# Expert results of a routed kernel: weighted by row and added to x in DRAM by accumulating transfers

## The chip, the cores and the metric

One Trainium2 chip, one core. The metric is the device time of one execution in microseconds; the median of three runs is compared. A profile of one execution shows what each engine (TensorE or PE, VectorE or DVE, ScalarE or ACT, GpSimd or POOL, the sync engine SP) and the 16 DMA engines of the core did.

## What is computed

A trunk of two layers over 512 tokens of width 1024, in 32-bit floats. Layer 0 mixes tokens with a Mamba-2 scan, layer 1 with a sparse attention; each layer ends with a hierarchical mixture of experts, the part that matters here:

```python
g_prob = softmax(t @ w_group + b_group)                  # 4 groups
g_val, g_idx = top_k(g_prob, 1)
e_logits = (t @ w_expert + b_expert).reshape(-1, 4, 4)   # 4 experts in each group
in_group = take_along_axis(e_logits, g_idx[:, :, None], axis=1)[:, 0]
e_val, e_idx = top_k(in_group, 2)
e_w = softmax(e_val) * g_val
...
hid = silu(t @ w1[e]) * (t @ w3[e])                      # 1024 -> 256
x = x + gate_f * sum over the two experts of e_w * (hid @ w2[e])
```

Both experts of a token lie in the same group.

## The kernel before

Tokens are dealt to the 16 experts on the chip. A block is 128 rows, one token to a row. The first eight blocks (NP) are pairs: rows 0 to 63 belong to one expert, rows 64 to 127 to another, in the kernel before experts 2b and 2b + 1. What an expert has beyond 64 tokens goes to further blocks of one expert each; five of these (SURE) are always run, more only when the router fills them, and with these inputs it does not. So 13 blocks (RUNS) run in each layer, in the order of BLOCK_AT, which mixes pairs and further blocks. An expert's weights are 3 MB, a pair loads two experts, a further block one; they go into six slots, the first six before or during the router. SP loads a slot again (lines 478 to 486) when the product that read it is done.

The work on one block: POOL gathers its rows of the normed x from DRAM (`gather`, line 634: `xg[b % 2]` by the column of `idx`), PE transposes them, VectorE and ACT scale four of the eight chunks each into `xgT`, PE forms the up products with w1 and w3 (`up`, line 1003), ACT and VectorE form the gated hidden values, PE transposes them and forms the down product (`down`, line 1027), VectorE multiplies it with the gate vector (`result`, lines 1989 and 1990) into `yo[b % 2]`, and ACT stores the 128 rows to `y_dram` (line 1456). PE runs one block ahead: up of b, hidden turn of b - 1, row turn of b + 1, down of b - 1.

The router (from line 1881) leaves for each token its two slots (`sloti`), and the matrices R (row within the block, one-hot) and Bm (block, one-hot, times the token's number). Their product (line 978) is the token of every slot, zero where a slot is empty; line 1945 turns it into `idx`, whose arrival (`d_idx`) releases the gathers. While these gathers are out, PE runs filler products (`busy`), six behind the product.

When all blocks are stored, POOL gathers each token's two result rows back, eight transfers for four tiles of 128 tokens (line 659). VectorE adds them to x with the weights wc1 and wc2 (lines 2028 to 2030), tile by tile. In layer 0 the next norm follows (`square` on ACT, line 1243, first; then POOL, VectorE, PE), and SP loads the attention's weights behind two marks of `x_up`; in layer 1 SP stores each tile of x to the output (line 528). Queues that issue transfers: SP for weights and output, ACT for stores, POOL for indirect ones, which are issued in program order by each. `y_dram` beyond the pairs is filled from the input early in the Mamba scan (line 446, 7.9 MB from DRAM to DRAM), so that no row is read that was never written.

## Time and profile before

| | us |
|---|---|
| median of 3 runs | 1345.84 |
| lowest, highest | 1339.89, 1347.86 |
| span of the profiled execution | 1341.9 |
| PE busy in the span | 1215.1 |
| VectorE busy | 645.0 |
| ACT busy | 375.4 |
| POOL busy | 184.2 |

The span runs from the first to the last instruction of the one execution that the profile shows; the rows below count from its start. Layer 0's router and blocks run from about 585 to 780 us, layer 1's from about 1120 to 1315 us. In the rows a DMA share of 1 means that all 16 engines moved packets for the whole stretch. PE busy is modelled for pipelined products. A landing is the time from a transfer's issue to its completion. In the chain each piece is what released the next.

### The profile page before, as it was taken

The page shows a single profiled execution, that of the slowest core. Times are in us where ns is not written, and L with a number is a line of the kernel's source. Part 1 is how long each engine was busy: PE and PEld are TensorE (multiplying, and loading weights), DVE is VectorE, ACT ScalarE, POOL GpSimd, SP SyncE. Part 2 cuts the span into 40 slices and gives each one's busy share as a digit, 9 for nine tenths or more (in the row PEclk, how much of TensorE's full clock was granted, in tenths as well). Part 3 has the DMA queues.
Part 4 walks back from the last instruction along what each step waited for, and adds up shares of the span by engine and source line. Part 5 has one row for each costly group of instructions (what it writes and reads, how often), then busy time and mean ns, then how long its engine had stood idle before and what let it go on. Part 6 is the DMA issues. An engine that isn't in the chain of part 4 may idle for free.

```text
span 1341.9 us, 14825 instructions
## 1 busy us (share of the span) xinstructions
PE 1215.1 (91%) x4799; PEld 639.9 (48%) x4799; DVE 645.0 (48%) x1374; ACT 375.4 (28%) x953; POOL 184.2 (14%) x281
## 2 busy tenths in 40 slices
PE   4899999999999999988999939998899898899991
PEld 2456666666666554443344324433554444444430
DVE  1347677676676643463233251068754325222323
ACT  2224443443444320021111122113264532111110
POOL 1003222232222330001000020011200000100002
PEclk9899999999999999999999968999999999899996
DMA  9822884725715625757999866000460006899986
GB/s 348 288 72 65 326 277 134 242 95 163 242 66 193 240 89 201 298 226 294 420 421 421 364 206 227 0 0 1 93 221 0 1 1 265 347 416 421 421 353 221
DMA packets 100521, 291.16 MB, mean 217 GB/s; under 512 B 16800, under 2 KB 49872, under 8 KB 84192
## 3 DMA queue, kind: packets, MB, share of 16 engines
q1 hardware_dynamic: 79568, 241.46, 47.8%
q10 hardware_dynamic: 14832, 26.77, 5.8%
q0 software_dynamic: 6048, 22.02, 4.4%
q8 instruction: 38, 0.62, 0.2%
q14 instruction: 35, 0.29, 0.1%
HBM read 270.24 MB, written 27.85 MB: 222 GB/s over the span
## 4 chain that ended last, share of the span: by engine, by line
PE 55%; issue 13%; DVE 8%; DMA 8%; SPq 8%; ACT 3%; DVEq 3%; POOL 2%; ACTq 0%; POOLq 0%
PE bank L680 45%; DMA wts<-in_moe_w 5%; SPq L424 4%; PE bank L822 2%; SPq L396 2%; DVE work L1600 1%; ACT xn L1551 1%; PE bank L1154 1%; SPq L428 1%; DVE wts L1600 1%; DMA work<-slot_rows,work 1%; POOL work L670 1%; DVE xn L2121 1%; DMA work<-xn_rows,work 1%; SPq L402 1%
## 5 line engine op out<-in xcount | busy, mean ns | idle before, releaser
L680 PE MATMUL bank<-wts 128*128 128x512 f32 (+1 forms) x1312 | 460.2, 503 | 3.7 <-DVE work L1600 2.9
L680 PE MATMUL bank<-wts,work 128*128 128x512 f32 (+1 forms) x1088 | 382.3, 607 | 18.8 <-DVEq L1972 6.8
L680 PEld LDWEIGHTS bank<-wts 128*128 128x128 f32 x1312 | 244.6, 191 | 184.6 <-issue 166.8
L680 PEld LDWEIGHTS bank<-wts,work 128*128 128x128 f32 (+1 forms) x1088 | 149.7, 170 | 225.3 <-issue 209.9
L1600 DVE SCALAR_TENSOR_TENSOR work<-work,bank 128x256 f32<-128x256 f32 x58 | 24.4, 420 | 201.8 <-ACT work L1445 177.6
L1237 ACT ACTIVATE work<-bank 128x512 f32<-128x512 f32 (+1 forms) x120 | 62.7, 538 | 183.2 <-PE bank L680 132.2
L1600 DVE SCALAR_TENSOR_TENSOR work<-work 128x512 f32<-128x512 f32 (+5 forms) x129 | 94.9, 736 | 39.4 <-ACT work L1514 20.5
L680 PE MATMUL bank<-work 128*64 128x512 f32 (+2 forms) x336 | 102.4, 569 | 4.8 <-DVEq L1943 3.1
L1600 DVE SCALAR_TENSOR_TENSOR wts<-wts,cond 128x1024 f32<-128x1024 f32 x68 | 87.9, 1292 | 4.1
L1445 ACT ACTIVATE work<-bank 128x256 f32<-128x256 f32 x26 | 10.0, 384 | 238.5 <-PE bank L680 238.5
L638 POOL DMA_INDIRECT work<-xn_rows,work x26 | 24.8, 954 | 269.9 <-PE bank L990 219.9
L1436 ACT ACTIVATE work<-bank,modcol,acol 128x128 f32<-128x128 f32 x104 | 39.2, 457 | 49.5 <-PE bank L990 49.5
L680 PEld LDWEIGHTS bank<-work 128*64 128x64 f32 (+1 forms) x336 | 34.5, 148 | 35.3 <-issue 27.2
L602 POOL TENSOR_TENSOR work<-work 128x256 f32<-128x256 f32 x32 | 27.8, 868 | 169.0 <-DVE work L1799 125.4
L1989 DVE TENSOR_TENSOR work<-bank,work 128x512 f32<-128x512 f32 x26 | 18.0, 692 | 61.4 <-PE bank L680 61.4
L1551 ACT ACTIVATE xn<-xn,work 128x128 f32<-128x128 f32 (+3 forms) x64 | 35.1, 550 | 37.7 <-DVE work L2125 37.7
L2121 DVE CUSTOM_DVE_ANT_0 xn<-bank,work 128x128 f32<-128x128 f32 (+3 forms) x64 | 27.8, 488 | 35.7 <-PE bank L1154 35.6
L1243 ACT ACTIVATE xn<-x_res 128x1024 f32<-128x1024 f32 x16 | 16.8, 1052 | 97.3 <-DVE x_res L1848 66.9
L564 POOL TENSOR_TENSOR rstd<-ssq,expo 128x1 f32<-128x1 f32 x16 | 9.1, 568 | 250.2 <-ACT ssq L1247 250.2
L680 PE MATMUL bank<-xn,work 128*64 128x512 f32 x96 | 42.2, 592 | 1.2 <-DMA work<-in_moe_w 1.2
L1355 ACT ACTIVATE work<-work 128x128 f32<-128x128 f32 x128 | 40.4, 387 | 1.5 <-DMA work<-running_sums 1.5
L1377 ACT ACTIVATE work<-work 128x256 f32<-128x256 f32 x32 | 13.3, 417 | 89.4 <-POOL work L604 89.4
(212 smaller groups left out, 1304.2 us busy)
## 6 DMA issues: line engine op xcount, KB each, us to landing
wts<-in_moe_w SPq DMA_DIRECT2D x90, 1024.0 KB, 22.6
wts<-in_ada_w SPq DMA_DIRECT2D x10, 4096.0 KB, 13.5
work<-in_moe_w SPq DMA_DIRECT2D x24, 1024.0 KB, 27.6
wts<-in_ssd_w_in SPq DMA_DIRECT2D x16, 1024.0 KB, 10.6
slot_rows<-work ACTq DMA_DIRECT2D x26, 512.0 KB
xn<-in_moe_w SPq DMA_DIRECT2D x12, 1024.0 KB, 17.9
wts<-in_ssd_w_in SPq DMA_DIRECT2D x16, 512.0 KB, 14.1
work<-running_sums ACTq DMA_DIRECT2D x32, 256.0 KB, 4.1
```

The lines of the kernel that those rows point to most:

```text
L396: sp.dma_start(gw[par][:, :, dst:dst + n], w_in[:, :, bass.DynSlice(g * n + col, n)]).then_inc(s, 16)
L424: sp.dma_start(w13[s][:, i], src).then_inc(sem(f"exp13_{s}.{l}"), 16)
L602: pool.tensor_tensor(yb, yb, skip, ALU.add)
L638: pool.indirect_dma_start(xg[b % 2], None, xn_dram[l], bass.IndirectOffsetOnAxis(ap=idx[:, BLOCK_AT[b]:BLOCK_AT[b] + 1], axis=0)).then_inc ...
L680: return pe.matmul(out, lhsT, rhs, start=(k == 0), stop=(k == n - 1))
L822: last = pe.matmul(bank[6][:, h * HD:(h + 1) * HD], wmat[:, h, :], xdt[:, h * HD:(h + 1) * HD], start=True, stop=True)
L1237: return act.activation(out, in_, ACT.Copy)
L1355: act.activation(sums[j % 2][:, h, :], sums[j % 2][:, h, :], ACT.Relu, bias=gacs[par][:, j, h:h + 1], scale=-1.0)
L1436: act.activation(xgT[par][:, 4 + k, :], bank[1][:, k * P:(k + 1) * P], ACT.Identity, bias=modcol[:, 3 * i, 4 + k:5 + k], scale=acol[:, i, ...
L1551: act.activation(Sm[u % 2][:, i, 0:w], Sm[u % 2][:, i, 0:w], ACT.Exp, bias=nmx[:, kv, i:i + 1], accum_out=rsum[:, tt % 2, 4 * kv + i:4 * k ...
L1600: return dve.scalar_tensor_tensor(out=out, in0=a, scalar=s, in1=b, op0=op0, op1=op1)
L2121: dve.tensor_tensor_reduce(out=Sm[u % 2][:, i, 0:w], in0=bank[i][:, 0:w], in1=sel[:, tt, 0:w], scale=HD ** -0.5, scalar=-3e38, op0=ALU.add ...
```

## The change

Per layer a DRAM tensor `acc_dram` of 1280 rows takes the place of `y_dram`. ACT writes x into its rows 512 to 1023 behind the router's second exponential (`acc_set`). Token numbers start at 512, so an empty slot still shows as zero; from the product VectorE makes `idx` (the row to gather) and `back` (the row to add to, for an empty slot one of the 256 rows at the end). A second product of R with Bm, now holding the weights, gives `wsl`, the weight of each row; `result` multiplies with it. R moves from `xg[0]` to `yo[1]`. The ACT stores and the eight gathers are gone. POOL instead issues for each block an indirect transfer with `compute_op=ALU.add` from `yo` to `acc_dram`, each behind the landing of the one before; the gathers of the first four blocks go ahead of these, and then the gather of b + 3 goes just before the scatter of b. A pair takes experts e and e + 4, of two groups, so that a token stands at most once in any one transfer. At the end of layer 0 SP reloads x from `acc_dram` in four tiles, each with its own mark for ACT's square, and starts the attention's loads without the marks of `x_up`; VectorE's norm steps follow as the plain sequence. At the end of layer 1 SP copies the four tiles from `acc_dram` to the output, DRAM to DRAM. The early fill shrinks to 256 rows for each layer. Two more small matters: marks are renumbered, and of the six filler products four remain, one before and three behind the second product.

```diff
 SURE = 5
+PAIRS = tuple((e, e + EG) for e in range(EG)) + tuple((e, e + EG) for e in range(2 * EG, 3 * EG))
 RUNS = NP + SURE
...
         xn_dram = [nc.dram_tensor(f"xn_rows{l}", (SEQ, D), F32, kind="Internal").ap() for l in range(2)]
-        y_dram = nc.dram_tensor("slot_rows", (NB * P, D), F32, kind="Internal").ap()
+        acc_dram = [nc.dram_tensor(f"summed_rows{l}", (2 * SEQ + 2 * P, D), F32, kind="Internal").ap() for l in range(2)]
 
...
         rowi = mv(2, NT, dt=I32)
-        R = xg[0].rearrange("p (n r) -> p n r", n=8)
+        R = yo[1].rearrange("p (n r) -> p n r", n=8)
         Bm = mv(8, NB)
         idx = mv(NB, dt=I32)
+        back = mv(NB, dt=I32)
+        wsl, unused = mv(NB), mv(NB)
         ovt = mv(OVER, NE)
...
 
-                    for n in range(0, OVER * P, SEQ):
-                        rows = min(SEQ, OVER * P - n)
-                        sp.dma_start(y_dram[NP * P + n:NP * P + n + rows, :], t["x"][0, 0:rows, :]).then_inc(sem("rows_set"), 16)
+                    for l in range(2):
+                        sp.dma_start(acc_dram[l][2 * SEQ:, :], t["x"][0, 0:2 * P, :]).then_inc(sem("rows_set"), 16)
 
...
             load_wo(7)
-            load_expert(0, 2, 2)
-            load_w2(0, 2, 2)
-            for e in range(2):
-                sp.wait_ge(sem("pe_wo"), 3 + e)
-                load_expert(0, e, e)
-                load_w2(0, e, e)
+
+            def load_first(l, s):
+                load_expert(l, PAIRS[s // 2][s % 2], s)
+                load_w2(l, PAIRS[s // 2][s % 2], s)
+
+            load_first(0, 2)
+            for s in range(2):
+                sp.wait_ge(sem("pe_wo"), 3 + s)
+                load_first(0, s)
 
             def moe_loads(l):
-                sp.wait_ge(sem(f"x_up.{1 + 2 * l}"), count(f"x_up.{1 + 2 * l}", NT))
-                load_expert(l, 5, 5)
-                load_w2(l, 5, 5)
+                sp.wait_ge(sem(f"x_up.{1 + l}"), count(f"x_up.{1 + l}", NT))
+                load_first(l, 5)
                 sp.wait_ge(sem(f"xn_stored.{l}"), count(f"xn_stored.{l}", 16))
                 sp.wait_ge(sem(f"n_tr.{1 + 2 * l}"), count(f"n_tr.{1 + 2 * l}", KD))
-                load_expert(l, 4, 4)
-                load_w2(l, 4, 4)
+                load_first(l, 4)
                 sp.wait_ge(sem(f"pe_rt.{l}"), count(f"pe_rt.{l}", 1))
                 sp.wait_ge(sem(f"gath{l}_0"), 16)
-                load_expert(l, 3, 3)
-                load_w2(l, 3, 3)
+                load_first(l, 3)
                 filling = overflow(sp, l)
...
                     if b < NP:
-                        return 2 * b + side
+                        return PAIRS[b][side]
                     return sp.value_load(ovi[0:1, b - NP:b - NP + 1], min_val=0, max_val=NE - 1)
...
 
+            sp.wait_ge(sem("acc_done.0"), count("acc_done.0", 1))
+            for tt in range(NT):
+                sp.dma_start(x[:, tt], acc_dram[0][SEQ + tt * P:SEQ + (tt + 1) * P, :]).then_inc(sem(f"x_back_{tt}"), 16)
             sp.wait_ge(sem("d_fin"), 1)
             sp.dma_start(wiw, dsa_in[:, :, OFF_WI + IH - 32:OFF_WI + IH]).then_inc(sem("wqi_in"), 16)
-            sp.wait_ge(sem("x_up.2"), count("x_up.2", 2))
             for i in range(2):
...
                 sp.dma_start(qkw[i * HD:(i + 1) * HD, 1:2], t["dsa_k_norm"].rearrange("o (d a) -> d (o a)", a=1)).then_inc(sem("wqi_in"), 16)
-            sp.wait_ge(sem("x_up.2"), count("x_up.2", 3))
             sp.dma_start(wqi, dsa_in[:, :, OFF_QI:OFF_QI + 512]).then_inc(sem("wkv_in"), 16)
...
             sp.wait_ge(sem("pe_qkv"), NT + 2)
-            for e in range(2):
-                load_expert(1, e, e)
-                load_w2(1, e, e)
+            for s in range(2):
+                load_first(1, s)
             sp.wait_ge(sem("pe_xo"), 2 * NT)
-            load_expert(1, 2, 2)
-            load_w2(1, 2, 2)
+            load_first(1, 2)
             moe_loads(1)
+            sp.wait_ge(sem("acc_done.1"), count("acc_done.1", 1))
             for i in range(NT):
-                sp.wait_ge(sem("x_up.4"), count("x_up.4", i + 1))
-                sp.dma_start(t["out"][0, i * P:(i + 1) * P, :], x[:, i, :]).then_inc(sem("out_stored"), 16)
+                sp.dma_start(t["out"][0, i * P:(i + 1) * P, :], acc_dram[1][SEQ + i * P:SEQ + (i + 1) * P, :]).then_inc(sem("out_stored"), 16)
             sp.wait_ge(sem("out_stored"), 16 * NT)
...
             pool.iota(iota_b[:], pattern=[[P, NB]], base=0, channel_multiplier=0, allow_small_or_imprecise_dtypes=True)
-            pool.iota(row64[:], pattern=[[HALF, NE]], base=0, channel_multiplier=0, allow_small_or_imprecise_dtypes=True)
-            pool.iota(over_base[:], pattern=[[-HALF, NE]], base=NP * P - HALF, channel_multiplier=0, allow_small_or_imprecise_dtypes=True)
-            pool.iota(tokid[:], pattern=[[P, NT]], base=0, channel_multiplier=1, allow_small_or_imprecise_dtypes=True)
+            pool.iota(row64[:], pattern=[[EG * P, 2], [HALF, 2], [P, EG]], base=0, channel_multiplier=0, allow_small_or_imprecise_dtypes=True)
+            pool.iota(over_base[:], pattern=[[-EG * P, 2], [-HALF, 2], [-P, EG]], base=NP * P - HALF, channel_multiplier=0, allow_small_or_imprecise_dtypes=True)
+            pool.iota(tokid[:], pattern=[[P, NT]], base=SEQ, channel_multiplier=1, allow_small_or_imprecise_dtypes=True)
             pool.iota(pref[:], pattern=[[0, NT], [-1, 4]], base=4, channel_multiplier=0, allow_small_or_imprecise_dtypes=True)
...
                                             ).then_inc(sem(f"gath{l}_{b % 2}"), 16)
-                for b in range(RUNS):
+                def landed(b):
+
+                    pool.wait_ge(sem(f"y_stored_{b % 2}.{l}"), count(f"y_stored_{b % 2}.{l}", 16 * (b // 2 + 1)))
+
+                def scatter(b):
+
+                    pool.wait_ge(sem(f"d_yo.{l}"), count(f"d_yo.{l}", b + 1))
+                    if b > 0:
+                        landed(b - 1)
+                    pool.indirect_dma_start(acc_dram[l], bass.IndirectOffsetOnAxis(ap=back[:, BLOCK_AT[b]:BLOCK_AT[b] + 1], axis=0),
+                                            yo[b % 2], None, compute_op=ALU.add).then_inc(sem(f"y_stored_{b % 2}.{l}"), 16)
+
+                for b in range(min(4, RUNS)):
                     gather(b)
+                pool.wait_ge(sem(f"acc_set.{l}"), count(f"acc_set.{l}", 16))
+                for b in range(RUNS - 1):
+                    if b > 0 and b + 3 < RUNS:
+                        gather(b + 3)
+                    scatter(b)
                 filling = overflow(pool, l)
+                with filled(pool, filling, SURE):
+                    gather(RUNS)
+                with filled(pool, filling, SURE + 1):
+                    gather(RUNS + 1)
+                scatter(RUNS - 1)
+                landed(RUNS - 1)
                 for first_ob in range(SURE, OVER, 5):
-                    with pool.If(filling > first_ob):
-                        for b in range(NP + first_ob, NP + first_ob + 5):
-                            with pool.If(filling > b - NP):
-                                gather(b)
-
-                for first_ob in range(SURE, OVER, 5):
-                    with pool.If(filling > first_ob):
-                        for b in range(NP + first_ob, NP + first_ob + 5):
-                            with pool.If(filling > b - NP):
-                                pool.wait_ge(sem(f"y_stored_{b % 2}.{l}"), count(f"y_stored_{b % 2}.{l}", 16 * (b // 2 + 1)))
-                for i in range(2):
-                    pool.wait_ge(sem(f"y_stored_{i}.{l}"), count(f"y_stored_{i}.{l}", 16 * len(range(i, RUNS, 2))))
-                for tt in range(NT):
-                    for c in range(2):
-                        pool.indirect_dma_start(yg[tt][c], None, y_dram,
-                                                bass.IndirectOffsetOnAxis(ap=sloti[:, c, tt:tt + 1], axis=0)
-                                                ).then_inc(sem(f"yg_{tt}.{l}"), 16)
-                return filling
+                    with filled(pool, filling, first_ob):
+                        for ob in range(first_ob, first_ob + 5):
+                            with filled(pool, filling, ob):
+                                if ob < OVER - 2:
+                                    with filled(pool, filling, ob + 2):
+                                        gather(NP + ob + 2)
+                                scatter(NP + ob)
+                                landed(NP + ob)
+                pool.sem_inc(sem(f"acc_done.{l}"), 1)
 
...
 
-                busy(6)
+                busy(1)
+                pe.wait_ge(sem(f"d_wsl.{l}"), count(f"d_wsl.{l}", 1))
+                for n in range(8):
+                    last = mm(bank[5][:, P:P + NB], R[:, n, :], Bm[:, n, :], n, 8)
+                last.then_inc(sem(f"pe_wsl.{l}"), 1)
+                busy(3)
                 pe.wait_ge(sem(f"d_idx.{l}"), count(f"d_idx.{l}", 1))
...
 
-                if i > 0:
-                    act.wait_ge(sem("x_up"), (i - 1) * NT + tt + 1)
+                if i == 2:
+                    act.wait_ge(sem(f"x_back_{tt}"), count(f"x_back_{tt}", 16))
+                elif i > 0:
+                    act.wait_ge(sem("x_up"), i // 2 * NT + tt + 1)
                 act.activation(xn[:, tt], x[:, tt], ACT.Square, accum_out=ssq[:, i, tt:tt + 1])
...
                 act.activation(g2, g2, ACT.Exp).then_inc(sem(f"a_r.{l}"), 1)
+                act.dma_start(acc_dram[l][SEQ:2 * SEQ, :].rearrange("(t p) d -> p t d", p=P), x[:]).then_inc(sem(f"acc_set.{l}"), 16)
 
...
                     copy(hidT.rearrange("p a b -> p (a b)"), bank[4][:, 0:2 * P]).then_inc(sem(f"a_ht.{l}"), 1)
-
-                def result(b):
-
-                    act.wait_ge(sem(f"d_yo.{l}"), count(f"d_yo.{l}", b + 1))
-                    act.dma_start(y_dram[BLOCK_AT[b] * P:(BLOCK_AT[b] + 1) * P, :], yo[b % 2]).then_inc(sem(f"y_stored_{b % 2}.{l}"), 16)
 
...
                 dve.drain().then_inc(sem(f"d_r.{l}"), 1)
+
+                dve.wait_ge(sem(f"a_r.{l}"), count(f"a_r.{l}", 2))
+                red(g1, gsh, ALU.add)
+                ts_(g3, g2, 1.0, None, ALU.add)
+                tt_(g1, g1, g3, ALU.mult)
+                dve.reciprocal(g1, g1)
+                dve.drain()
+                ts_(wc1, g1, 0.5, None, ALU.mult)
+                tt_(wc2, wc1, g2, ALU.mult)
+
                 dve.wait_ge(sem(f"pe_idx.{l}"), count(f"pe_idx.{l}", 1))
-                dve.tensor_copy(idx, bank[6][:, 0:NB]).then_inc(sem(f"d_idx.{l}"), 1)
+                dve.tensor_scalar(idx, bank[6][:, 0:NB], -float(SEQ), 0.0, ALU.add, ALU.max)
+                dve.tensor_scalar(unused, bank[6][:, 0:NB], 0.0, 2.0, ALU.is_equal, ALU.mult)
+                dve.drain()
+                stt(back, unused, tokid[:, 0:1], bank[6][:, 0:NB], ALU.mult, ALU.add).then_inc(sem(f"d_idx.{l}"), 1)
+                for c, wc in ((0, wc1), (1, wc2)):
+                    some = Bm[:, c * NT:(c + 1) * NT]
+                    ins = stt(some, some, 0.0, bc(wc, NB), ALU.is_gt, ALU.mult)
+                ins.then_inc(sem(f"d_wsl.{l}"), 1)
 
...
                 gate(i, (2, 3), gatebc)
-
-                dve.wait_ge(sem(f"a_r.{l}"), count(f"a_r.{l}", 2))
-                red(g1, gsh, ALU.add)
-                ts_(g3, g2, 1.0, None, ALU.add)
-                tt_(g1, g1, g3, ALU.mult)
-                dve.reciprocal(g1, g1)
-                dve.drain()
-                ts_(wc1, g1, 0.5, None, ALU.mult)
-                tt_(wc2, wc1, g2, ALU.mult)
+                dve.wait_ge(sem(f"pe_wsl.{l}"), count(f"pe_wsl.{l}", 1))
+                dve.tensor_copy(wsl, bank[5][:, P:P + NB])
+                dve.drain()
 
...
                         dve.wait_ge(sem(f"y_stored_{par}.{l}"), count(f"y_stored_{par}.{l}", 16 * (b // 2)))
-                    dve.tensor_tensor(yo[par][:, 0:512], bank[6][:], gatebc[:, 0:512], ALU.mult)
-                    dve.tensor_tensor(yo[par][:, 512:], bank[7][:], gatebc[:, 512:], ALU.mult)
+                    w = wsl[:, BLOCK_AT[b]:BLOCK_AT[b] + 1]
+                    stt(yo[par][:, 0:512], bank[6][:], w, gatebc[:, 0:512], ALU.mult, ALU.mult)
+                    stt(yo[par][:, 512:], bank[7][:], w, gatebc[:, 512:], ALU.mult, ALU.mult)
                     dve.drain().then_inc(sem(f"d_yo.{l}"), 1)
...
 
-                for tt in range(NT):
-                    dve.wait_ge(sem(f"yg_{tt}.{l}"), count(f"yg_{tt}.{l}", 32))
-                    stt(x[:, tt], yg[tt][0], wc1[:, tt:tt + 1], x[:, tt], ALU.mult, ALU.add)
-                    dve.drain()
-                    stt(x[:, tt], yg[tt][1], wc2[:, tt:tt + 1], x[:, tt], ALU.mult, ALU.add
-                        ).then_inc(sem(f"x_up.{2 + 2 * l}"), 1)
-                    if l == 0 and tt > 0:
-                        scaled(2, tt - 1)
-                    if l == 0 and tt > 1:
-                        tile_out(2, tt - 2)
-
             moe(0)
...
 
+            scaled(2, 0)
+            scaled(2, 1)
+            tile_out(2, 0)
+            scaled(2, 2)
+            tile_out(2, 1)
             scaled(2, 3)
```

## Rows read from the trace of the kernel before

**Rows 1.** Busy time by stretch, both expert stages: length, engines, PE clock, DMA share, GB/s.

```profile
640.00:700.00 60.00, 60.00 (x248) 25.79 (x245) 18.31 (x42) 11.16 (x30) 4.70 (x5) 1.00 1.01 420
...
730.00:760.00 30.00, 26.91 (x108) 11.52 (x107) 9.54 (x23) 5.88 (x16) 0.94 (x1) 1.00 1.02 422
...
1175.00:1230.00 55.00, 55.00 (x233) 23.00 (x230) 14.93 (x34) 9.19 (x25) 3.76 (x4) 1.00 1.02 419
```

**Rows 2.** Timeline, end of the first expert stage: start, duration, instruction, [idle before, releaser].

```profile
758.78 0.33 ACTq L1456 DMA_DIRECT2D slot_rows<-work  x1
...
760.01 8.70 PE L680 MATMUL bank<-wts,work 128*64 128x512 f32 x32 [2.62 <-DMA wts<-in_moe_w]
...
774.71 5.43 ACTq L1456 DMA_DIRECT2D slot_rows<-work  x2
```

**Rows 3.** Chain that ended last, 720 to 830 us: start, duration, what.

```profile
730.17 29.70 DMA wts<-in_moe_w
...
774.77 3.67 PE bank L680 x16
...
779.82 3.90 DMA slot_rows<-work
...
787.71 6.10 DMA work<-slot_rows,work
...
804.43 1.06 ACT xn L1243
```

**Rows 4.** Chain, 560 to 640 us: first gather of the first expert stage.

```profile
608.31 0.19 DVE work L1945
...
609.39 4.69 DMA work<-xn_rows,work
```

**Rows 5.** The same view in finer stretches, before and behind the saturated part.

```profile
595.00:600.00 5.00, 3.89 (x13) 1.83 (x12) 3.62 (x22) 0.20 (x1) 0.00 (x0) 1.00 0.68 221
...
605.00:610.00 5.00, 3.69 (x21) 2.74 (x22) 2.50 (x10) 0.00 (x0) 0.61 (x1) 1.00 0.42 174
...
765.00:770.00 5.00, 4.53 (x21) 1.70 (x18) 0.76 (x2) 0.77 (x2) 0.00 (x0) 1.00 0.39 163
```

**Rows 6.** Chain, 1290 to 1342 us: end of the kernel.

```profile
1310.71 3.67 PE bank L680 x16
...
1315.75 3.07 DMA slot_rows<-work
...
1328.00 8.19 DMA work<-slot_rows,work
...
1337.57 1.28 DVE x_res L1600
```

**Rows 7.** DMA queues between 600 and 770 us: packets, MB, share of 16 engines.

```profile
q1 hardware_dynamic: 7320, 53.28, 75.8%
q0 software_dynamic: 1872, 6.82, 10.6%
q10 hardware_dynamic: 1584, 5.77, 8.3%
```

**Rows 8.** Gathers of line 638 between 640 and 760 us, and their landing.

```profile
L638 POOL DMA_INDIRECT work<-xn_rows,work x8: 939/940/940, 648.8 to 730.2; - x8
...
DMA to landing us min/median/max: 8.4/8.9/10.0
```

**Rows 9.** Stores of line 1456, 600 to 790 us: count, ns, first and last start.

```profile
L1456 ACTq DMA_DIRECT2D slot_rows<-work x13: 324/326/346, 641.7 to 779.8; - x13
```

**Rows 10.** Chain, 1100 to 1160 us: first gather of the second expert stage.

```profile
1143.22 6.37 DMA work<-xn_rows,work
```

**Rows 11.** Stretch behind the DRAM to DRAM copies of line 446, same view.

```profile
142.00:146.00 4.00, 4.00 (x19) 2.90 (x18) 1.46 (x4) 1.81 (x6) 2.55 (x7) 1.00 1.02 421
```

**Rows 12.** Output stores, line 528: landing.

```profile
DMA to landing us min/median/max: 2.6/4.7/7.1
```

**Rows 13.** Timeline, 800 to 806 us: evictions of one token tile on ScalarE.

```profile
801.15 1.49 ACT L1256 ACTIVATE wts<-bank,modcol,acol 128x128 f32<-128x128 f32 x4
```

More of the change, by code:

```diff
@@ L125, in count @@
             elif use:
-                value = value + (int(use) - (base == "x_up")) * PER_USE[base]
+                value = value + (int(use) - (base == "x_up")) * PER_USE[base] + SECOND_LIFE.get(base, (base, 0))[1]
+            else:
+                value = value + SECOND_LIFE.get(base, (base, 0))[1]
             return value + (base in CREDIT)
@@ L272, in build @@
         yo = [mv(D) for _ in range(2)]
-        yg = [[slot[4][:, (2 * i + c) * D:(2 * i + c + 1) * D] for c in range(2)] for i in range(2)] + [
-            xg, [v.rearrange("p k t -> p (k t)") for v in xgT]]
         gatebc = mv(D)
@@ L1466, in moe @@
                         turned(b + 1)
-                        result(b - 1)
                 hidden_turned(RUNS - 1)
-                result(RUNS - 2)
                 filling = overflow(act, l)
@@ L1476, in moe @@
                     turned(RUNS + 1)
-                result(RUNS - 1)
                 for first_ob in range(SURE, OVER, 5):
@@ L1489, in moe @@
                                         turned(NP + ob + 2)
-                                result(NP + ob)
             load_router(act, 0)
@@ L2148, in output @@
                 if hh == 1:
-                    ins.then_inc(sem("x_up.3"), 1)
+                    ins.then_inc(sem("x_up.2"), 1)
                 dve.drain()
```

24 lines of the change are left out of this document (12 added, 12 removed).

## The prediction

> **What bounds the kernel now.** I read the expert stages first, because every edit but one lies in them. The busy time by stretch shows two resources full at once from 640 us on: TensorE is busy for the whole of 640 to 700 us, and the 16 DMA engines stand at a share of 1.01 to 1.02 and 420 GB/s up to 760 us; the second expert stage looks the same [rows 1]. Two full engines need a third view to say which of them ends last. The timeline gives it: at 760.01 TensorE starts the last block's first product after 2.62 us of waiting for an expert weight, and behind that it waits for no weight [rows 2]. The chain says how deep the backlog is: that weight was issued at 730.17 and took 29.70 us to land [rows 3], although a transfer of half its size lands within 5 us on a quiet queue (4.69 us, [rows 4]). So DMA sets the moment at which the last block can start, by a small margin, and the margin is what the change works on. From 765 us on DMA falls quiet [rows 5] and a purely serial tail follows [rows 3, 6]: last product, store, eight gathers one behind the other on GpSimd, two additions per token tile on VectorE, then the next norm or the store of the output.
>
> The DMA queues of 600 to 770 us give the price of a transfer in time of all 16 engines. q10 holds ACT's 11 stores of 0.52 MB: 8.3% of 170 us is 14.1 us, 1.28 us each. q0 holds the 13 gathers: 10.6% is 18.0 us, 1.39 us each [rows 7]. These are prices of throughput; the latency of one gather is 4.69 us when the queues are fairly quiet and 8.9 us in the full stage [rows 4, 8].
>
> **The change, part by part.**
>
> (1) Stores become accumulating scatters. Each of the 26 stores of 0.52 MB becomes an indirect transfer which reads the block's 128 rows from SBUF, reads the same number of rows from DRAM and writes their sums. The trace has no accumulating transfer, so I bound it. From below: it costs the engines what the store costs, 1.28 us, if the second read is free; extra 0. From above: each of the three streams (two reads, one write) takes its own turn, 1.28 + 2 x 1.39, extra 2.8 us. I take the store and one gather-like read, extra 1.4 us, since in the rows a transfer with one read and one write costs about 1.3 us, whichever way it goes, and here exactly one read is added. How many count? The stores start from 641.7 to 779.8 us [rows 9], the eleventh at 758.78, just before the weight that ends the wait lands [rows 2, 3]. So ten lie ahead of it, each in a stretch where the engines are full [rows 1]: 10 x 1.4 = 14 us. TensorE already waits there, so nothing covers this: the last block starts 14 us later. Two stages: +28 us. The second stage has the same share of 1.02 [rows 1].
>
> The Trainium skill, "Collectives: The Full Stack", section "Stop ④ — SDMA + CCE", describes an add inside a DMA as read-read-write, with the add itself free. No run here shows its rate yet. By that page the extra would be one read, and the sum stays as it is; a reading in which the add costs nothing at all would strike the 28 us.
>
> (2) Setting the sums. ACT now writes x (2.1 MB) to DRAM once per layer, right behind the second exponential of the router. At the rate of q10 [rows 7] that is 5.1 us of all engines. In the first stage the engines are idle for 1.6 us of 595 to 600 and 2.9 us of 605 to 610 [rows 5], and more behind; so most of it is absorbed. What it can hold up is the first gather. Bounds: 0, or the difference between the first gather of the two stages, 6.37 - 4.69 = 1.7 us, the second having had a load beside it [rows 4, 10]. I take 1 us per stage.
>
> (3) Router. Between the rank product and the release of the gathers stands one conversion of 0.19 us [rows 4]. Now there are three small operations in a row, with a drain: +0.5 us per stage. The row weights themselves (the seven small operations moved up, two masks, one copy, and 8 narrow products on TensorE) run while VectorE waits for the rank product and while TensorE waits the 4.69 us for the first gather, in place of 2 of the 6 filler products; if that cover were gone they would cost about 2 us. Parts 2 and 3 together: +3 us.
>
> (4) Weighting per block. Two tensor-tensor products per block become two scalar-tensor-tensor products of the same shape. VectorE is busy for 18.31 of 60 us there [rows 1]: nothing. ACT loses 26 issues, and POOL gains them; a gather's issue is 0.94 us [rows 8] and the block takes (758.78 - 641.7)/10 = 11.7 us [rows 2, 9], so POOL has room.
>
> (5) Order on POOL. Each scatter waits until the one before has landed, and the gather of block b+4 now stands behind scatter b. From the end of the down product of b to the transposes of b+4 lie about 19 us (two block periods of 11.7 less one down product of 3.67 and its turns [rows 3]); the gather goes out some 3.6 us into that (1.4 us from the product's end to the result [rows 3], then two issues of 0.94 us and their gaps [rows 8]), so it may take 15 us instead of its 8.9 [rows 8]. With a scatter ahead of it on the same queue it should just fit: nothing, and the rival below otherwise. Which experts form a pair changes neither the number of loads nor of products: nothing. The initial DRAM to DRAM copies shrink from 7.9 to 2.1 MB in a stretch where TensorE is busy without a gap [rows 11]: nothing.
>
> (6) First tail. Before: the results of the last two blocks, 11 and 12 counted from 0, are ready at 774.7 and 779.8 [rows 2, 3]; store 3.90, gathers, additions; the last of the four tiles enters the norm at 804.43. After: scatter 11 goes out at 774.8, scatter 12 only when that has landed. A quiet scatter: 4.69 for a gather, 1.4 for the second read and 0.4 for its turnaround, 6.5 us (bounds 4.7 and 8.9). So 781.3, then 788.0. The reload of x, four tiles: the shortest landing of such a tile is 2.6 [rows 12] and the last store took 3.07 [rows 6]; I take 3.1, first tile at 791.3. Then ACT takes three squares of 1.06 plus 0.5 [rows 3], one tile's evictions 1.49 [rows 13], and the fourth square starts at about 798: 6 us earlier than 804.43. The loads of the next stage's weights, which stood behind x_up, move forward too. -6 us.
>
> (7) Second tail. Before: 1310.71, then the end at 1341.9, over a last addition at 1337.57 and a store [rows 6, 12]. After: scatter 11 from 1310.7 to 1317.2, scatter 12 from 1317.4 to 1323.9, then four DRAM to DRAM copies. Such copies run in the full stretch of [rows 11] at 421 GB/s, so 2.1 MB take 5.0 us, plus 2.6: end at 1331.7. -10 us (if such a copy ran at half the rate, -5).
>
> Sum: +28 + 3 - 6 - 10 = +15 us. Against the profiled span, 1341.9 + 15 = 1356.9. The median of the runs, 1345.84, stands 4 us above that span; I carry that over: **1361 us**.
>
> **The rivals.**
>
> A, the accumulate is free for the engines. The write side or the latency is what its price is, and the second read vanishes in it. For it: a store costs less engine time than a gather [rows 7]. Against it: every engine is full, so an added read must take somebody's slot. The 28 us go: 3 - 6 - 10 = -13, 1333 us; with a quiet landing of 4.7 as well (-1.8 for each of four scatters), 1326 us. This is the side of faster. It decides once the extra per scatter is below 0.65 us, where 20 x extra equals the 13 us of gain.
>
> B, the accumulate costs all three streams. Extra 2.8 us: 56 + 3 - 16 = +43, 1389 us; with landings of 8.9 in the tails 10 us more, 1399 us.
>
> C, the chain of scatters becomes the bound. A gather takes 4.2 us longer in the full stage than on the quieter queue [rows 4, 8]; a scatter with two reads may meet that delay twice, 6.5 + 2 x 4.2 = 15 us, and it must land before the next is issued. The block period is 11.7 us, 13.1 with part 1. From 13.1 us on the chain decides; at 15 us it costs 12 x (15 - 11.7) = 40 us a stage instead of 14, so 1361 + 52 = 1413 us. For it: the landing of the gathers. Against it: slower blocks mean fewer weights in flight, which shortens the landing, so the full price is unlikely. A gather that comes late behind its scatter has the same sign. The Trainium skill, "DMA: Bandwidth & Descriptors", section "Rules for kernel authors", says that an accumulating DMA beside another access of the same bytes loses writes and must wait for the earlier one's semaphore. No run here shows that; by it the chain stands, as the code has it, and the sum includes it either way.
>
> **How the numbers follow.** Forecast (extra of 0.7 to 2 us) 0.45; A 0.20; B 0.20; C 0.15. The likeliest one's own range is 1346 to 1375. The range of all: 1331 to 1398, which leaves about 0.08 below (the better half of A) and 0.12 above (most of C). About 1% (13.5 us) is what a measurement of this kernel can tell from no change: faster means below 1332.4, slower above 1359.3. Faster: 0.10, half of A. Same: the other half of A and 0.18 of the forecast, 0.28. Slower: 0.62.
>
> **What would show it.** Right: the q0 queue takes roughly 13 x (1.39 + 2.7) us of engine time per stage; TensorE waits for a weight of the last block, or of several late blocks together, for about 16 us instead of 2.62; scatters land 6 to 7 us apart in the tails; the fourth square starts 23 us, not 29.7 us, behind the result of the last block but one. Wrong: no added wait for weights (A); POOL waiting for landed scatters in the middle of the stage, and VectorE or TensorE behind it (C); TensorE waiting for gathers (part 5). The forecast falls first with the engine time of one accumulating scatter, which is worth 20 us for each microsecond.

## The result: 1360.7 us, 15 us slower

| | kernel before | changed kernel |
|---|---|---|
| median of the runs | 1345.32 us (1339.89 to 1347.86) | 1360.68 us (1356.21 to 1363.90) |
| ratio | | 1.0126, 95% interval 1.0095 to 1.0157 |
| span of the profiled execution, granted clock | 1341.9 us, 0.964 | 1362.2 us, 0.954 |

The forecast was 1361.0 in 1331 to 1398, slower. The two medians by themselves divide to 1.0114, inside the interval; 1360.7 lies 1.4 us above the forecast's own mark for slower, 1359.3. The two profiled spans differ by 20.3 us and the medians by 15.4. The difference between these two is this: in code that both kernels share, the norm ahead of the first expert stage starts at 570.6 us before and at 574.8 after. In the eleven profiles of this study it starts at 570.6 to 571.8 in four (before, e2, e5, e7) and at 574.4 to 575.0 in seven (after, e1, e3, e4, e6, e8, e9), in variants of both kernels. Two stretches account for it. Between 39 and 95 us the profile of after loses 3.6 us, and between 453 and 495 us another 1.7; it was 1.0 us ahead at 39. In both stretches its granted clock is the lower one. By stretch, before and then after (us, busy PE, PEld, DVE, ACT, POOL, PEclk, DMA share, GB/s):

```profile
80.00:90.00 10.00, 7.11 (x32) 5.63 (x31) 7.25 (x11) 4.86 (x9) 0.00 (x0) 1.00 0.22 60
```

```profile
80.00:90.00 10.00, 8.04 (x31) 6.47 (x30) 6.23 (x9) 4.23 (x8) 0.00 (x0) 0.83 0.17 60
```

```profile
460.00:500.00 40.00, 37.57 (x141) 20.30 (x140) 22.64 (x38) 10.95 (x32) 13.50 (x15) 1.00 0.36 133
```

```profile
460.00:500.00 40.00, 37.57 (x122) 19.47 (x120) 20.99 (x35) 10.33 (x30) 12.90 (x14) 0.96 0.38 148
```

Of the two it is the first that parts the eleven profiles: from 80 to 90 us the clock is 1.00 in the four early ones and 0.83 in the seven late ones. From 460 to 500 us it is 1.00 in before and e5 alone, and 0.96 in the other nine, e2 and e7 among them. What makes the clock fall in one execution and not in another is not shown. So 4.2 of the 20.3 us are not the change's, and about 16 are.

**Where they went.** Points that both traces have, in us. "Landed" is the issue of the expert load that waits for the first gather; blocks are counted from 0.

| stretch | before | after | difference | forecast |
|---|---|---|---|---|
| norm to first gather landed, stage one | 43.6 | 45.9 | +2.4 | +1.5 |
| landed to the rows of block 12, stage one | 138.6 | 150.8 | +12.2 | +14 |
| first product of block 12 to the next stage's first product | 54.5 | 49.25 | -5.25 | -6 |
| norm to first gather landed, stage two | 35.3 | 37.15 | +1.9 | +1.5 |
| landed to the rows of block 12, stage two | 139.0 | 150.65 | +11.6 | +14 |
| first product of block 12 to the end | 45.9 | 38.0 | -7.9 | -10 |

With +1.1 in what lies between, these give +16.0.

**The stage.** First and last of the same three stretches as [rows 1], after:

```profile
640.00:700.00 60.00, 60.00 (x259) 25.20 (x256) 17.66 (x40) 11.15 (x30) 12.85 (x10) 1.00 1.02 383
...
730.00:760.00 30.00, 25.14 (x92) 10.60 (x91) 7.07 (x16) 4.14 (x13) 5.13 (x4) 0.89 1.02 388
...
1190.00:1245.00 55.00, 55.00 (x234) 22.87 (x232) 15.88 (x36) 9.46 (x26) 12.85 (x10) 1.00 1.02 384
```

The DMA share is 1.02 as before, but the same full engines now count 383 to 388 GB/s instead of 420, since a byte that is accumulated is counted once and takes longer. TensorE has gone from 26.9 to 25.1 of 30 us in the second stretch, and its clock to 0.89. The three waits for weights in the timeline (start, duration, instruction, [idle before, releaser]), after; before had one of 2.62 [rows 2]:

```profile
720.90 8.68 PE L694 MATMUL bank<-wts,work 128*64 128x512 f32 x32 [3.45 <-DMA wts<-in_moe_w]
750.79 1.09 PE L694 MATMUL bank<-xn,work 128*64 128x512 f32 x1 [4.86 <-DMA work<-in_moe_w]
779.24 1.12 PE L694 MATMUL bank<-wts,work 128*64 128x512 f32 x2 [3.02 <-DMA wts<-in_moe_w]
```

The queues between 600 and 770 us as in [rows 7], after, and below it the landing of the ten scatters issued from 649.8 to 766.4 us:

```profile
q1 hardware_dynamic: 6618, 48.25, 69.2%
q0 software_dynamic: 3168, 11.54, 24.3%
q10 hardware_dynamic: 663, 2.58, 3.7%
```

```profile
L650 POOL DMA_INDIRECT summed_rows<-work x10: 1569/1580/1622, 649.8 to 766.4; - x10
...
DMA to landing us min/median/max: 10.1/10.3/10.9
```

q0 took 24.3% of 170 us, 41.3 us. Its 11.54 MB are 13 gathers and 9 scatters of 0.52 MB. The gathers at their old 1.39 us are 18.0; the scatters have 23.3, **2.59 us each, 1.31 more than the store's 1.28**.

**The tails.** Chain of what ended last, after, in the first tail and then at the end of the kernel:

```profile
794.13 6.17 DMA summed_rows<-work
...
801.05 7.12 DMA summed_rows<-work
...
808.86 0.34 SPq L502
...
819.38 9.07 DMA wts<-in_dsa_w_in
...
828.49 6.54 PE bank L694 x9
```

```profile
1339.32 6.04 DMA summed_rows<-work
...
1346.10 1.55 POOL summed_rows L650
```

The result of block 11 leaves at 794.13, that of block 12 at 801.05 once the first has landed, and x is reloaded from 808.86. The answers to [rows 3] are these: the fourth square (ACT) starts at 818.58, 24.4 us behind block 11's result instead of 29.7 (forecast 23). At the end the kernel needs 22.9 us from that result instead of 31.2 [rows 6].

### The profile page after: what moved, and what is told of

It is laid out like the page before. It is cut to its first block, busy times and chain, and to the rows that moved or that the text cites. A ratio compares the mean times of both kernels' runs of the same rounds, so it can differ in the third digit from the quotient of the medians.

```text
span 1362.2 us, 14877 instructions
## 1 busy us (share of the span) xinstructions
PE 1230.7 (90%) x4823; PEld 651.0 (48%) x4823; DVE 629.8 (46%) x1368; ACT 375.1 (28%) x953; POOL 209.8 (15%) x291
## 4 chain that ended last, share of the span: by engine, by line
PE 67%; DMA 10%; SPq 7%; DVE 6%; ACT 3%; issue 2%; DVEq 2%; ACTq 0%; POOL 0%; POOLq 0%
PE bank L694 53%; DMA work<-in_moe_w 6%; DMA summed_rows<-work 3%; PE bank L836 2%; PE bank L970 2%; SPq L426 2%; SPq L430 2%; PE bank L1122 1%; SPq L398 1%; DVE work L1613 1%; ACT xn L1564 1%; DVE wts L1613 1%; PE bank L1173 1%; DVE xn L2140 1%; PE bank L1004 1%
## 5 line engine op out<-in xcount | busy, mean ns | idle before, releaser
L694 PE MATMUL bank<-wts 128*128 128x512 f32 (+1 forms) x1312 | 466.8, 508 | 5.4 <-DVE work L1613 2.9
L694 PEld LDWEIGHTS bank<-wts 128*128 128x128 f32 x1312 | 247.7, 193 | 189.6 <-issue 169.1
L1613 DVE SCALAR_TENSOR_TENSOR work<-work,bank 128x256 f32<-128x256 f32 x58 | 24.3, 420 | 221.4 <-ACT work L1467 195.5
L694 PE MATMUL bank<-work 128*64 128x512 f32 (+2 forms) x368 | 113.5, 564 | 4.8 <-DVEq L1956 3.1
L1613 DVE SCALAR_TENSOR_TENSOR work<-work 128x512 f32<-128x512 f32 (+6 forms) x133 | 95.7, 722 | 42.0 <-ACT work L1527 21.4
L1256 ACT ACTIVATE work<-bank 128x512 f32<-128x512 f32 (+1 forms) x120 | 62.8, 538 | 187.3 <-PE bank L694 139.0
L650 POOL DMA_INDIRECT summed_rows<-work x26 | 41.0, 1578 | 270.9 <-DVEq L2016 260.3
L1613 DVE SCALAR_TENSOR_TENSOR work<-bank,work 128x512 f32<-128x512 f32 x52 | 36.6, 747 | 61.6 <-PE bank L694 61.6
L694 PEld LDWEIGHTS bank<-work 128*64 128x64 f32 (+1 forms) x368 | 42.5, 166 | 36.3 <-issue 26.6
L694 PE MATMUL bank<-xn,work 128*64 128x512 f32 x96 | 46.8, 645 | 9.8 <-DMA work<-in_moe_w 9.8
L1564 ACT ACTIVATE xn<-xn,work 128x128 f32<-128x128 f32 (+3 forms) x64 | 35.1, 550 | 36.9 <-DVE work L2144 36.9
L970 PE MATMUL bank<-ones,ident 128*128 128x512 f32 x68 | 40.1, 744 | 0.0
```

Source lines behind the costliest of these rows:

```text
L650: pool.indirect_dma_start(acc_dram[l], bass.IndirectOffsetOnAxis(ap=back[:, BLOCK_AT[b]:BLOCK_AT[b] + 1], axis=0), yo[b % 2], None, comput ...
L694: return pe.matmul(out, lhsT, rhs, start=(k == 0), stop=(k == n - 1))
L970: pe.matmul(bank[b][:].rearrange("p (a q) -> p a q", q=P), ident[:], rep(ones[:], 4), start=True, stop=True)
L1256: return act.activation(out, in_, ACT.Copy)
L1564: act.activation(Sm[u % 2][:, i, 0:w], Sm[u % 2][:, i, 0:w], ACT.Exp, bias=nmx[:, kv, i:i + 1], accum_out=rsum[:, tt % 2, 4 * kv + i:4 * k ...
L1613: return dve.scalar_tensor_tensor(out=out, in0=a, scalar=s, in1=b, op0=op0, op1=op1)
```

## The experiments

Theory T is the forecast's: the DMA engines are full, so the added read of each accumulating scatter delays the late blocks' weights. Its main rivals are C, in which the chain of scatters that wait for each other sets the pace, and A, in which the accumulate costs the engines nothing. Besides the medians I compare three intervals: landed to the rows of block 12 in stage one and in stage two, and from the norm before stage one to the rows of block 12 in stage two, which has both stages, both routers and the first tail in it.

| run | median us | ratio (95%) | stage one | stage two | norm to block 12 of stage two |
|---|---|---|---|---|---|
| before | 1345.3 | 1 | 138.6 | 139.0 | 718.1 |
| after | 1360.7 | 1.0126 | 150.8 | 150.65 | 742.3 |
| e1 plain scatter | 1357.3 | 1.0082 (1.0049 to 1.0114) | 138.5 | 137.25 | 712.2 |
| e2 before, stored twice | 1367.6 | 1.0172 (1.0152 to 1.0193) | 151.3 | 152.1 | 742.7 |
| e3 before, x written too | 1346.8 | 1.0012 (0.9991 to 1.0034) | 138.2 | 139.9 | 718.2 |
| e4 own rows, no chain | 1387.2 | 1.0317 (1.0295 to 1.0340) | 151.9 | 150.1 | 739.0 |
| e5 after, empty rows skipped | 1352.5 | 1.0071 (1.0047 to 1.0095) | 147.9 | 147.8 | 735.8 |
| e6 before, empty rows skipped | 1336.0 | 0.9936 (0.9913 to 0.9958) | 137.2 | 137.1 | 708.9 |
| e7 x written later | 1363.3 | 1.0154 (1.0117 to 1.0191) | 154.2 | 152.9 | 743.1 |
| e8 pairs alone | 1345.5 | 1.0005 (0.9983 to 1.0027) | 138.8 | 138.9 | 718.6 |
| e9 no fillers | 1364.0 | 1.0147 (1.0113 to 1.0180) | 152.2 | 151.05 | 743.4 |

**e1, the scatter without its add.**

```diff
-                                            yo[b % 2], None, compute_op=ALU.add)
+                                            yo[b % 2], None)
```

> The changed kernel, except that the 26 scatters overwrite their rows and add nothing (so the experts' sum is left out: a row keeps the last block's result). Chain, order on POOL, rows and bytes written stay. Theory T (the second read of each accumulating transfer takes time of DMA engines that are full; ten lie ahead of the last weight of a stage, 1.3 us each): the stretch from the first up product to the last block's up product falls from 153.6 us to about 143, the wait for the last weights from 4.9 + 3.0 us to about 3, in all about 1361 - 2 x 10.5 = 1340 us. Theory C (the scatters one behind the other, each waited for, hold the stage): a landing gets shorter by 1 or 2 us only, the chain stays, 1356 us or more.

The values that reach the second layer are other ones, and its router fills one block more, the rows of which come 30.4 us behind those of block 12. The same holds for e4. So their medians say nothing, and I compare up to block 12 of the second stage, where the work is the same. There e1 stands at 712.2 us against 742.3: the add is worth 30 us up to there. Its queues between 600 and 770 us:

```profile
q1 hardware_dynamic: 7181, 52.35, 74.8%
q0 software_dynamic: 3333, 12.15, 18.1%
```

```profile
L650 POOL DMA_INDIRECT summed_rows<-work x11: 976/978/1001, 649.5 to 765.3; - x11
...
DMA to landing us min/median/max: 8.5/8.6/9.6
```

18.1% is 30.8 us; less 18.0 for the gathers, 12.7 us are left for the 10.2 scatters in 5.33 MB: 1.25 us each. An indirect transfer costs what the store costs, and it is the add that takes it from 1.25 to 2.59. The chain of waits on POOL is still in e1 and costs nothing. It is also the measure of rival A: with a free add the kernel would stand 5.9 us ahead of before at block 12 (718.1 to 712.2), and with the second tail's -7.9 some 14 us ahead at the end, where A had worked out -13.

**e2, before with every result stored twice** (the second time to rows that nobody reads).

```diff
+                    act.dma_start(spare[BLOCK_AT[b] * P:(BLOCK_AT[b] + 1) * P, :], yo[b % 2]).then_inc(sem(f"y_stored_{b % 2}.{l}"), 16)
```

> The kernel before, with each block's result stored a second time to rows that nobody reads: one more 0.52 MB transfer for each block, no chain, no scatter. T: ten of them lie ahead of the last weight, 10 x 1.28 = 12.8 us a stage, and TensorE waits some 15 us for weights in place of 2.6; with about 1.3 us more at each tail 1345 + 25.6 + 2.6 = 1373 us. C or any theory in which the bytes are hidden: 1345 to 1349 us.

Plain stores of 1.28 us on another queue, no chain, no gather moved: both stages grow by 12.7 and 13.1 us, as much as in the changed kernel, and TensorE waits for weights in the same three blocks:

```profile
717.37 8.79 PE L681 MATMUL bank<-wts,work 128*64 128x512 f32 x32 [4.74 <-DMA wts<-in_moe_w]
747.07 1.09 PE L681 MATMUL bank<-xn,work 128*64 128x512 f32 x1 [4.58 <-DMA work<-in_moe_w]
774.38 6.19 PE L681 MATMUL bank<-wts,work 128*64 128x512 f32 x27 [1.38 <-DMA wts<-in_moe_w]
```

Expected were 28 us in all, measured 23 (1367.6 against 1344.5). What matters is time of the engines, not who takes it. This is the plainest sight of T.

**e3, before with x written to DRAM as the changed kernel does it**, right behind the router's second exponential.

```diff
+                act.dma_start(set_dram[l].rearrange("(t p) d -> p t d", p=P), x[:]).then_inc(sem("sums_stored"), 16)
```

> The kernel before, with x written to DRAM behind the router's second exponential as in the changed kernel, and read by nobody. T: the write (2.1 MB, 5.1 us of all engines) fills idle time and holds up the first gather by about 2 us a stage, 1347 to 1351 us. Rival R (what the router stage lost comes from the added operations on VectorE and the second narrow product, not from the write): 1345 us, first gather lands in 4.7 us as before.

1346.8, and 718.2 against 718.1 us at block 12. The write is absorbed. The forecast's 1 us per stage for it is not to be told from nothing.

**e4, no chain, no accumulating into common rows:** each block's scatter adds into rows of its own, and none waits for the one before.

```diff
-                stt(back, unused, tokid[:, 0:1], bank[6][:, 0:NB], ALU.mult, ALU.add)
+                stt(back, iota_b[:], tokid[:, 0:1], iota_b[:], ALU.add, ALU.bypass)
-                    if b > 0:
-                        landed(b - 1)
```

> The changed kernel, except that each block adds to 128 rows of its own, so that no scatter waits for the landing of another (the experts' sum does not reach x: it is left out). More rows are filled from the input early, beside the scan. T: DMA work is the same, so the stage keeps its length; in each tail scatter 12 goes out about 2 us earlier, 1361 - 4 = 1357 us. C: the stage falls back by most of its 10 us, 1337 to 1343 us.

Stage one 151.9, stage two 150.1: with the chain gone the stages are as long as with it, and the scatters take 1574/1582/1622 ns to issue and 10.2/10.3/10.9 us to land. Rival C is refuted, and so is a theory in which rows that meet in DRAM cost the time. Only the first tail gains, 2.5 us from block 12's first product to the reload of x (27.1 instead of 29.6), since the scatter of block 12 is issued 5.2 us behind that of block 11 instead of 6.9.

**e5 and e6, the empty rows of the blocks skipped in the gathers** (38% of 13 x 128 rows; they fetched row 0), in the changed kernel and in the kernel before. The lines are e6's; in e5, where token numbers start at 512, the bound is 2 * SEQ - 1.

```diff
+                                            bounds_check=SEQ - 1, oob_is_err=False
```

> The changed kernel; the gathers leave out the empty rows of the blocks (38% of 13 x 128) instead of fetching row 0 for them. Everything is computed as before. Theory T (the DMA engines are full, and each microsecond of them that ten blocks cost delays the late blocks by as much): 10 gathers x 0.38 x 1.39 = 5.3 us less per stage; the rows of the last block are transposed 143.4 instead of 148.7 us behind those of the first; total about 1350. Rival S (a skipped row takes its turn on the queue like another, or the gathers are not what the weights compete with): 148.7, total about 1361.

> The kernel before with the same: its gathers leave out the empty rows. T: before stands only 2.2 us per stage above what TensorE alone needs (138.5 against the 136.3 us of the run with plain scatters), so 5.3 us of relief take 2.2 us per stage, 136.3 us from the first to the last block's rows, and total about 1340. Rival S: no change, 1344.5.

q0 in e6, where it has the 13 gathers alone, between 600 and 770 us:

```profile
q0 software_dynamic: 1872, 4.20, 6.9%
```

11.7 instead of 18.0 us: 0.90 instead of 1.39 us a gather. The packets are as many as in [rows 7], the bytes fewer. Rival S (a skipped row takes its turn as before) is refuted in both. In the first stage of e6 TensorE is the only bound left and waits for no weight any more; in the second a wait of 1.59 us is left for the last block, and was 2.63 before. The same stretches as in [rows 1]:

```profile
640.00:700.00 60.00, 60.00 (x261) 25.59 (x258) 17.39 (x41) 11.84 (x32) 4.95 (x5) 1.00 1.01 419
730.00:760.00 30.00, 30.00 (x120) 13.72 (x120) 8.94 (x22) 6.59 (x18) 0.99 (x1) 1.00 1.01 421
```

With 1336.0 us, 0.64% below the kernel before (1344.1 in the same runs), **e6 is the fastest kernel of the study**: its two stages take 137.2 and 137.1 us. That is 1.4 and 1.9 us less than before. In the first stage another 4.6 us follow, since block 12 no longer waits for its weight and its products no longer slow down behind that wait: from its rows to the fourth square of the next norm it is 47.1 us (757.31 to 804.40) and was 51.7 (752.75 to 804.43). The DMA share is still 1.01, so it alone doesn't say who is late. In e5 the relief of 4.9 us (10 gathers x 0.49) shortens the stages by only 2.9 and 2.8. The waits of SyncE say where the rest went, in after and then in e5, 615 to 770 us:

```profile
SPq L477 <- PE bank L694: 18.7, 4, 9.7
SPq L426 <- PE bank L694: 18.5, 3, 7.1
...
SPq L430 <- PE bank L694: 6.1, 2, 3.1
```

```profile
SPq L478 <- PE bank L696: 24.7, 5, 10.2
SPq L426 <- PE bank L696: 23.3, 5, 7.1
...
SPq L430 <- PE bank L696: 8.2, 3, 3.1
```

Loads wait for TensorE to free their buffer: 56.2 us in e5 against 43.3. Part of what the queues save is saved while no load may be issued yet (over the 10 us that begin 4.3 us behind the landing of the first gather, the DMA share falls from 0.71 to 0.65), and helps nobody.

**e7, x written into the sums behind the first block's eviction** instead of beside the first gather (one line of ACT moved).

> The changed kernel; the store of x into the sums is issued behind the eviction of the first block's rows, no longer beside the first gather. T: the first gather no longer shares the engines with 2.1 MB, so its rows come about 1.6 us sooner in each stage (7.05 to 5.5, 8.6 to 7.0), but 5.1 us of transfer now lie in the full stretch and delay the late blocks: 148.7 to about 153, total about 1367. Rival U (there is room for that store in the first blocks too, as in the run where the kernel before wrote x out and stayed within 2 us): the late blocks are not later, total about 1357.

The first gather lands 4.55 and 5.36 us behind its issue instead of 4.94 and 7.12, so part of what the stages grow in the table, 3.4 and 2.3 us, is only their earlier beginning. From the rows of block 0 to those of block 12, the count in which the expectation is put, the first stage takes 151.6 us instead of 148.7 and the second 149.6 instead of 149.1. T expected 153 in the first, rival U no change: the 5.1 us of transfer cost 2.9 and 0.5 us, which lies between the two and decides for neither. The rows of block 0 come no sooner: 7.15 us behind the gather's issue, not the 5.5 expected. The landing wasn't what they waited for; TensorE's fillers ran until then, as in the changed kernel. The total, 1363.3, cannot be told from 1360.7 by the intervals.

**e8, the pairs alone.** The kernel before, with experts e and e + 4 as a pair.

> The kernel before with the experts of two groups paired and nothing else: same number of loads, products, gathers and stores. Both theories: no change, 1344.5 within 3. If it is over 1350, a part of what the change cost lies in the pairing, and the price put on the accumulating transfers is too high.

No change: 1345.5.

**e9, the changed kernel without the fillers behind the row weights' products.**

```diff
                 last.then_inc(sem(f"pe_wsl.{l}"), 1)
-                busy(3)
```

> The changed kernel without the three filler products behind the products of the row weights. In the changed kernel the first gather has landed at 620.76 us (the loads that wait for it are issued then), but TensorE transposes its rows only at 622.87, because the fillers ahead of them in the program run until then at the low clock; 1.5 us are lost in the same way in the second stage. Theory T (the late blocks wait for weights, and what counts is the time from the landing of the first gather, 150.8 us until the last block's rows): the first block starts about 2 us sooner, or its products run at the lower clock for want of fillers, and neither matters: total 1361 within 2. Rival V (the router's delay and the stage add up): 1361 - 3.6 = 1357.

The timeline of TensorE, after and then e9:

```profile
615.28 3.61 PE L694 MATMUL bank<-work 128*128 128x23 f32 x16
618.71 4.32 PE L970 MATMUL bank<-ones,ident 128*128 128x512 f32 x6
622.87 1.05 PE L1004 MATMUL bank<-ident,work 128*128 128x128 f32 x8
```

```profile
614.85 3.45 PE L694 MATMUL bank<-work 128*128 128x23 f32 x16
619.44 1.94 PE L1004 MATMUL bank<-ident,work 128*128 128x128 f32 x8 [1.14 <-DMA work<-xn_rows,work]
```

Without the fillers the first rows are transposed as soon as they land, 3.4 us sooner (622.87 to 619.44; 1.4 us of this is an earlier landing); the norm began within 0.2 us of the other's. Yet the rows of block 1 come at 632.69 us in e9 and at 632.67 in after, and from there on the two stay together, to the rows of block 12 at 771.54 and 771.59. The head start is gone after one block, before the stretch in which TensorE waits for weights. The first block takes 13.2 us in e9 and 9.8 in after, and the granted clock says why. After and then e9:

```profile
620.00:625.00 5.00, 3.92 (x13) 1.96 (x12) 1.37 (x4) 0.98 (x3) 0.80 (x1) 0.83 0.83 290
625.00:630.00 5.00, 4.35 (x22) 1.82 (x23) 0.00 (x0) 0.53 (x2) 0.13 (x1) 1.00 0.99 401
```

```profile
620.00:625.00 5.00, 3.27 (x13) 1.74 (x13) 1.37 (x4) 1.50 (x4) 0.93 (x1) 0.50 0.87 261
625.00:630.00 5.00, 5.00 (x18) 1.58 (x16) 0.00 (x0) 0.00 (x0) 0.00 (x0) 0.67 0.98 397
```

So e9 shows what the fillers are worth: the time for which they hold TensorE beyond the landing comes back as clock in the first block, and leaving them out wins nothing (median 1364.0). It is no test of T, nor of rival V, in which router and stage add up and 1357 was to come, because no later block began sooner. Whether an earlier start of a whole stage would shift its end stays open. T rests on e1, e2 and e4.

## Why the prediction was right

The direction, the sum and the mechanism held. The sum against the span was +15 (1356.9); measured are +16.0 with the late start of the norm set aside, and the forecast of 1361 is within 0.4 us of the median. That close a hit has luck in it: the terms were off by 1 to 4 us with both signs, and the +4 carried over from span to median belonged to the one profiled execution of before.

- **Part 1, the scatter: right, a little too dear.** 1.31 us extra per scatter (1.34 against e1's plain scatter) for a forecast of 1.4. Each of the ten ahead of the last block delayed it by 1.2 us, 12.2 and 11.6 us instead of 14. The remainder may lie where e5 points: not every microsecond of the queues falls into a time in which a load could run. e1 (add gone, 12 us gone), e2 (a plain store added, 13 us come) and e4 (chain gone, nothing gone) hold this step together. Rival B, with 2.8 us extra, falls with the same 1.31. The rule of the Trainium skill ("Collectives: The Full Stack", "Stop ④ — SDMA + CCE"), that an add inside a DMA is read-read-write, agrees with the trace: 1.25 us for read and write, 2.59 with the second read. That the added time is the read's and not the add's is the rule's; no run here takes the two apart.
- The wait came in another shape. Forecast were about 16 us for a weight of the last blocks. There are three waits of 3.45, 4.86 and 3.02, 11.3 us against 2.62; the first two lie ahead of the rows of block 12, in blocks 8 and 10. These two blocks take 17.1 and 18.9 us instead of 11.8, 4.1 us more than their waits. That is mostly clock: the 32 products behind the first wait take 8.68 us, and 7.09 where none is ahead.
- **Part 2, setting the sums: 0, not 1.** e3.
- **Part 3, the router: failed in its cover, with little effect.** The seven operations, the masks and the products of the row weights were to run under the first gather's 4.69 us. But they end at 618.9, and the three fillers behind them in TensorE's program run at the low clock until 622.9, 2.1 us beyond the landing (1.5 in stage two). I had counted fillers at the fast clock and forgotten that work which covers a wait also ends it late. It cost little: the rows of block 1 come 11.9 us behind the landing instead of 11.3, since the first block, at the higher clock, takes 9.8 us instead of 11.3. These 0.6 us are a part of the 12.2. e9 gets nothing back by leaving the fillers out. The index operations grew from 0.19 us to 0.60 (614.30 to 614.90), as forecast. Whether the +2.4 and +1.9 us up to the landing are the change's stays open. With the old operations that interval was 43.6, 45.4, 45.4, 45.4, 44.5 us in stage one (before, e2, e3, e6, e8) and 35.3, 35.4, 37.2, 33.8, 35.1 in stage two; with the new ones it lay between 44.75 and 45.9, and between 34.8 and 37.3.
- **Parts 4 and 5, weighting, POOL, pairs: right.** POOL went from 4.70 to 12.85 of 60 us, and a scatter's issue takes it 1.58 us, not the gather's 0.94. Gathers now land in 12.2 us instead of 8.9, within the 15 that they had; TensorE waits for none. Scatters land in 10.3 us, inside the block's 11.7. That is closer than I had it: by these two numbers blocks of less than 10.3 us would meet C, which no run tries.
- **Part 6, first tail: -5.25 for -6,** with scatters of 6.17 and 7.12 us instead of 6.5. One clause failed: the next stage's weights do not come sooner. The reload of x now stands ahead of them on SyncE, and the small transfers of the norm's weights behind it (L506, L507) hold the queue until 819.38, so that the load of 9.07 us lands when TensorE has waited 0.75 us for it.
- **Part 7, second tail: -7.9 for -10.** The two scatters came as forecast, 6.8 us apart. The four DRAM to DRAM copies start at 1352.86 and end 9.3 us later, not 7.6: they land in 4.2/5.9/7.0 us, one by one.

## What to carry to other kernels

Where the DMA engines are full, price each transfer in engine time, reads and writes apart: an accumulating transfer of 0.52 MB costs two plain ones, and moving a sum from VectorE, which had time, to the queues, which had none, loses what the shorter tails win. Here 1.3 us on each of ten transfers inside a stage were worth 12 us at its end. When a change wins time at one point, look one block further whether it is still there: in e9 3.4 us at the start of the stage were gone by the rows of the next block, because TensorE ran them at the lower clock. Before making transfers do more, look for those that carry nothing: skipping the empty rows of the gathers won 8 us (1344.1 to 1336.0) on the kernel before.

## What had not been expected of the hardware

- The accumulating scatter doubles the engine time (1.25 to 2.59 us) but lengthens the landing under load only from 8.6 to 10.3 us, and POOL's issue from 0.98 to 1.58 us.
- Rows that a bounds check leaves out of an indirect gather still count as packets (1872 with and without) but not as bytes (6.82 to 4.20 MB), and the engine time falls by 35% for 38% of the rows: 1.39 to 0.90 us.
- Quiet and loaded landings lie close for the scatter, 6.0 to 7.1 and 10.3 us.
- Identical code ahead of the expert stages starts them at one of two times 3 to 4 us apart, with the granted clock at 1.00 or 0.83 from 80 to 90 us; a single pair of profiles can't resolve less than that unless the start is set aside.
- Fillers that held TensorE 2.1 us beyond the landing they covered were free: without them the first block ran at a granted clock of 0.50 and 0.67 and took 13.2 us instead of 9.8.
